# Five and six token buffers in the output stages, a gate row over SyncE's queue, evictions ahead of norm work, and bf16 weights loaded in two parts

**Profiler page.** The page is one execution under the profiler, slowest core; times in us unless marked ns, Lnnn a source line. Parts: engine busy times, 40 slices in busy tenths (PEclk is TensorE's granted clock), DMA queues, the critical chain, the costliest instruction groups (busy, mean ns, idle before and its releaser), DMA issues.

```text
span 1349.8 us, 20310 instructions; the slowest of 8 cores (1320.5 to 1349.8 us)
## 1 busy us (share of the span) xinstructions
PE 922.9 (68%) x6481; PEld 445.9 (33%) x6481; DVE 896.4 (66%) x1401; ACT 862.4 (64%) x1254; POOL 133.9 (10%) x139
## 2 busy tenths in 40 slices
PE   1359967676775678887898378976755557641892
PEld 1234433333342334443444233432222222210341
DVE  2446768888788514454454266655998889888955
ACT  4577779698886714554656343447878887795322
POOL 0100101001010151030000210001022220110000
PEclk9999989798897889998999788998877788776896
DMA  8950122104012195677120988661222211008676
GB/s 286 238 114 5 18 23 25 20 1 44 2 18 23 14 148 52 79 103 84 44 33 1 180 172 224 206 193 16 20 20 20 20 10 10 5 1 201 221 211 225
DMA packets 114136, 112.36 MB, mean 83 GB/s; under 512 B 69040, under 2 KB 91760, under 8 KB 113520
## 3 DMA queue, kind: packets, MB, share of 16 engines
q0 software_dynamic: 81728, 34.61, 22.8%
q1 hardware_dynamic: 32304, 76.44, 18.3%
HBM read 116.77 MB, written 24.15 MB: 104 GB/s over the span
## 4 chain that ended last, share of the span: by engine, by line
PE 30%; DVE 23%; DMA 16%; issue 16%; ACT 12%; POOLq 1%; POOL 1%; DVEq 1%; SPq 1%; ACTq 0%
DVE phase L1315 10%; PE psum L800 8%; PE psum L616 6%; DVE phase L1307 6%; PE psum L904 5%; DMA y_all<-phase 4%; DVE phase L1318 3%; DMA phase<-w_mod 3%; PE psum L668 3%; DMA phase<-w_out_o 2%; DMA phase<-gscr 2%; DMA phase<-xall 2%; ACT phase L1098 2%; DVE persist L1307 1%; ACT persist L997 1%
## 5 line engine op out<-in xcount | busy, mean ns | idle before, releaser
L616 PE MATMUL psum<-persist 128*128 128x512 bf16 x1280 | 325.9, 408 | 125.8 <-ACT phase L1258 93.9
L1307 DVE TENSOR_TENSOR phase<-psum,phase 128x512 f32<-128x512 f32 (+4 forms) x220 | 148.5, 695 | 152.3 <-ACT phase L1181 54.3
L616 PEld LDWEIGHTS psum<-persist 128*128 128x128 bf16 x1280 | 128.7, 104 | 300.9 <-issue 183.2
L800 PE MATMUL psum<-persist 128*128 128x512 bf16 x640 | 152.1, 386 | 28.9 <-POOLq L1935 11.4
L904 PE MATMUL psum<-phase,persist 128*128 128x512 bf16 x640 | 146.1, 387 | 13.6 <-DMA phase<-w_out_o 9.9
L987 ACT ACTIVATE phase<-phase 128x1024 bf16<-128x1024 f32 x60 | 63.3, 1055 | 128.3 <-DVE phase L1307 119.5
L1315 DVE SCALAR_TENSOR_TENSOR phase<-phase,psum 128x128 f32<-128x128 f32 x304 | 105.2, 346 | 38.1 <-PE psum L704 7.2
L1315 DVE SCALAR_TENSOR_TENSOR phase<-psum,persist,phase 128x256 bf16<-128x256 f32 (+4 forms) x131 | 107.2, 863 | 12.7 <-ACT phase L1064 4.0
L1163 ACT ACTIVATE phase<-phase 128x768 bf16<-128x768 f32 (+1 forms) x64 | 50.3, 791 | 92.7 <-DVE phase L1307 90.4
L1315 DVE SCALAR_TENSOR_TENSOR phase<-phase 128x512 bf16<-128x512 f32 (+3 forms) x84 | 96.8, 1183 | 16.8 <-ACT phase L1250 12.2
L1307 DVE TENSOR_TENSOR phase<-phase 128x2560 f32<-128x2560 f32 (+6 forms) x61 | 81.4, 1346 | 28.7 <-ACT phase L1273 26.6
(11 more groups left out here) (146 smaller groups left out, 1398.3 us busy)
## 6 DMA issues: line engine op xcount, KB each, us to landing
phase<-xall SPq DMA_DIRECT2D x20, 1024.0 KB, 13.3
xres<-phase SPq DMA_DIRECT2D x10, 1024.0 KB, 8.9
phase<-xres SPq DMA_DIRECT2D x10, 1024.0 KB, 6.6
y_all<-phase SPq DMA_DIRECT2D x10, 1024.0 KB, 8.6
phase<-w_mod SPq DMA_DIRECT2D x8, 1024.0 KB, 16.9
persist<-w_in_e POOLq DMA_DIRECT2D x32, 256.0 KB, 10.3
persist<-w_mod POOLq DMA_DIRECT2D x11, 512.0 KB, 8.5
phase<-pm SPq DMA_DIRECT2D x4, 1280.0 KB, 8.7
```

The lines of the kernel that those rows point to most:

```text
L616: ins = pe.matmul(out, lhsT=w[:, k, c0:c0 + n], rhs=rhs_of(k), start=k == 0, stop=k == 7)
L800: ins = pe.matmul(bk, lhsT=w[:, k, c0:c0 + 128], rhs=hT_all[:, k, t0:t0 + 512], start=k == 0, stop=k == 7)
L1307: return dve.tensor_tensor(out=out, in0=in0, in1=in1, op=op)
```

**Old kernel.**

| | us |
|---|---|
| median of 3 runs (lowest to highest) | 1344.78 (1342.72 to 1349.61) |
| the profiled execution, its time | 1351.3 |
| its span, slowest core (all cores) | 1349.8 (1320.5 to 1349.8) |
| busy TensorE / VectorE / ScalarE / GpSimd | 922.9 / 896.4 / 862.4 / 133.9 |
| VectorE's wait for the gate row late in the attention, ending at 778.9 | 24.0 |
| TensorE's wait for `w_out_o` ahead of the last stage | 9.9 |
| VectorE's waits for `phase<-xres` (token loads) after 1250, in total | 25.4 |
| last product `persist<-phase` of the recurrence on VectorE ends | 1249.6 |
| VectorE works on the weights (`gated`), then starts its first eviction of the last stage | 1258.6 |
| VectorE's time for one context tile of the last stage | 3.9 |
| TensorE busy in 1300 to 1330 / 1330 to 1350 | 24.84 / 0.00 |

**Computes.**

```python
def even_mixer(h, w_in, w_out, ...):          # layer 0
    ...                                       # HGRN2 recurrence | neighbourhood attention
    y = jnp.concatenate([o_a * silu(g_a), o_b * silu(g_b)], axis=-1)
    return y @ w_out, s_fin, kh, vh

def odd_mixer(h, w_in, w_out, ...):           # layer 1
    xb, g = jnp.split(h @ w_in, 2, axis=-1)
    xc = centred_dwconv(xb, conv_w, conv_b)
    ...                                       # gates, decay a, input u, two linear recurrences
    y = (outs[0] + outs[1]) * silu(g)
    return y @ w_out, finals

for l in range(2):
    shift, scale, gate = adaln(cond, w_mod[l], b_mod[l])
    h = rmsnorm(x, norm_gain[l]) * (1 + scale) + shift
    x = x + gate * mixer_l(h)
y = rmsnorm(x, final_gain)
```

**Patch.**

- The first output stage gets five `xin` buffers (two more, loaded at the end of the attention), the last stage six (three more, loaded once the recurrence's last product is done). Each slot has its own load and store semaphores. Two buffers of the recurrence, `u10` and `a0`, change places; its first users wait for other stores than before.
- The gate row of layer 0 for the latent tokens (`gscr` broadcast to 128 partitions, 512 KB) is issued by SyncE, after the last bias table and ahead of the key and value outputs. Before, GpSimd issued it between the fourth and the fifth block of `w_out_e`.
- In the first output stage ScalarE does `turned` ahead of the wait for the tile's residual and its `rms`, and VectorE does it ahead of `scale` of the tile before.
- The first half of the plain `w_out_o` (2 MB read, to 1 MB of bf16) is loaded after `rg_v` of block 6, the second half after `rg_y` of block 6, as all of it was before.

```diff
@@ -184,7 +184,7 @@
-    RG_AT = dict(xc0=0, u00=2560, a1=5120, a2=7680, xcb=10240, gw0=11520, gw1=11776, gs=12032, xc1=13312, u01=15872, u10=18432, u11=20992, a0=23552, end=26112)
+    RG_AT = dict(xc0=0, u00=2560, a1=5120, a2=7680, xcb=10240, gw0=11520, gw1=11776, gs=12032, xc1=13312, u01=15872, a0=18432, u11=20992, u10=23552, end=26112)
@@ -248,7 +248,7 @@
             L.tmp = at(9216, 1024)
-            L.xin = [at(c0, 2048).rearrange("p (j n) -> p j n", j=2) for c0 in (12032, 15616, 17664)]
+            L.xin = [at(c0, 2048).rearrange("p (j n) -> p j n", j=2) for c0 in (12032, 15616, 17664, 23080, 25128)]
             L.xn = [at(20480 + 512 * n, 512).bitcast(BF16) for n in range(4)]
@@ -261,7 +261,7 @@
             L.fg = at("xc0", 1024, 4096)
-            L.xin = [at(name, 2048).rearrange("p (j n) -> p j n", j=2) for name in ("xc1", "a1", "u01")]
+            L.xin = [at(name, 2048).rearrange("p (j n) -> p j n", j=2) for name in ("xc1", "a1", "u01", "u10", "u11", "a0")]
             L.junk = at("xc1", 512, 2048).bitcast(BF16)
@@ -570,8 +570,12 @@
+    OUT_DEPTH = [5, 6]
+    XIN = ["xin0", "xin1", "xin2", "xraw0", "xraw1", "xraw2"]
+    XST = ["xst0", "xst1", "xst2", "wraw0", "wraw1", "wraw2"]
+
     def out_slot(l, jp):
-        return OUT_PAIRS[l].index(jp) % 3
+        return OUT_PAIRS[l].index(jp) % OUT_DEPTH[l]
@@ -599,9 +603,9 @@
-    def load_bare(e, l):
-
-        for k in range(0, 8, 2):
+    def load_bare(e, l, k0=0, k1=8):
+
+        for k in range(k0, k1, 2):
             src = (w_out_e, w_out_o)[l][k * 128:(k + 2) * 128, :].rearrange("(k p) n -> p k n", p=128)
@@ -1198,10 +1202,10 @@
             for j, i in enumerate(OUT_TILES[l]):
+                if l == 0 and j >= 5 and j % 4 == 1:
+                    turned(p, 1, OUT_TILES[0][j - 5] // 4)
                 q.wait_ge(*sg["out_res"].at((p, i, 1)))
                 rms(p, i, out_x(L, l, i), L.junk, L.stats[:, 2 * i:2 * i + 1])
-                if l == 0 and j >= 5 and j % 4 == 1:
-                    turned(p, 1, OUT_TILES[0][j - 5] // 4)
             if l == 0:
@@ -1215,7 +1219,8 @@
                 if c == 1:
-                    q.wait_ge(*sg["xst0"].at((0, OUT_PAIRS[0][9])))
+                    for n in (5, 8, 9):
+                        q.wait_ge(*sg[XST[n % 5]].at(("st", 0, OUT_PAIRS[0][n])))
                 for s_, cols in ((1, slice(2048, 2560)), (0, slice(0, 2048)))[:1 if c == 0 else 2]:
@@ -1227,12 +1232,9 @@
                 a, u = L.a[(2 * c + d) % 3], L.u[c % 2][d]
-                if c == 0 and d == 0:
-                    for n in (6, 7):
-                        q.wait_ge(*sg[f"okv{n % 2}"].at((plan.index(("attn",)), n)))
-                if c == 0 and d == 1:
-                    for n in (7, 8):
-                        q.wait_ge(*sg[f"xst{n % 3}"].at((0, OUT_PAIRS[0][n])))
+                if c == 0:
+                    n = (7, 6)[d]
+                    q.wait_ge(*sg[XST[n % 5]].at(("st", 0, OUT_PAIRS[0][n])))
                 if 2 * c + d >= 3:
@@ -1621,7 +1623,7 @@
             def add(i):
-                q.wait_ge(*sg[f"xin{out_slot(l, i // 2)}"].at((p, i // 2)))
+                q.wait_ge(*sg[XIN[out_slot(l, i // 2)]].at((p, i // 2)))
                 xt = out_x(L, l, i)
@@ -1667,10 +1669,10 @@
                 add(i)
+                if l == 0 and j >= 5 and j % 4 == 1:
+                    turned(p, 1, tiles[j - 5] // 4)
                 if j >= 1:
                     scale(tiles[j - 1])
-                if l == 0 and j >= 5 and j % 4 == 1:
-                    turned(p, 1, tiles[j - 5] // 4)
             scale(tiles[-1])
@@ -1862,11 +1864,6 @@
                 load_wout(pool, 0, k)
-            q.wait_ge(*sg["at_pv"].at((at_step(3, "P", 0), 1)))
-            q.wait_ge(*sg["at_x"].at(("V", 3, 3)))
-            for slot in range(2):
-                q.wait_ge(*sg[f"gate_out{slot}"].at(AT_GATES[2 + slot]))
-            load_gate(pool, 0, 0, "gate_t0")
             for k in range(4, 8):
@@ -1923,8 +1920,10 @@
                     cast(c + 1)
+            q.wait_ge(*sg["rg_v"].at((6, 1)))
+            load_bare(pool, 1, 0, 4)
             q.wait_ge(*sg["rg_y"].at(6))
-            load_bare(pool, 1)
+            load_bare(pool, 1, 4, 8)
@@ -2003,6 +2002,11 @@
             table(3)
+            q.wait_ge(*sg["at_pv"].at((at_step(3, "P", 0), 1)))
+            q.wait_ge(*sg["at_x"].at(("V", 3, 3)))
+            for slot in range(2):
+                q.wait_ge(*sg[f"gate_out{slot}"].at(AT_GATES[2 + slot]))
+            load_gate(sp, 0, 0, "gate_t0")
             for n in range(8):
@@ -2016,27 +2020,32 @@
             first_x(2)
+            q.wait_ge(*sg["at_y"].at(19))
+            for n in (6, 7):
+                q.wait_ge(*sg[f"okv{n % 2}"].at((p, n)))
+            first_x(3)
+            first_x(4)
...
             jp = OUT_PAIRS[0][n]
-            sp.dma_start(out=lays[po].xin[n], in_=xall[256 * jp:256 * (jp + 1), :].rearrange("(j p) n -> p j n", p=128)).then_inc(*sg[f"xin{n}"].up((po, jp), 16))
+            sp.dma_start(out=lays[po].xin[n], in_=xall[256 * jp:256 * (jp + 1), :].rearrange("(j p) n -> p j n", p=128)).then_inc(*sg[XIN[n]].up((po, jp), 16))
...
-            pairs = OUT_PAIRS[l]
+            pairs, depth = OUT_PAIRS[l], OUT_DEPTH[l]
...
                 jp = pairs[n]
-                if n >= 3:
-                    q.wait_ge(*sg[f"xst{n % 3}"].at((l, pairs[n - 3])))
+                if n >= depth:
+                    q.wait_ge(*sg[XST[n % depth]].at(("st", l, pairs[n - depth])))
                     if l == 0:
-                        q.wait_ge(*sg["xn"].at((p, 2 * pairs[n - 3] + 1)))
+                        q.wait_ge(*sg["xn"].at((p, 2 * pairs[n - depth] + 1)))
                 if l == 1:
-                    q.wait_ge(*sg[f"xst{out_slot(0, jp)}"].at((0, jp)))
-                sp.dma_start(out=L.xin[n % 3], in_=src[256 * jp:256 * (jp + 1), :].rearrange("(j p) n -> p j n", p=128)).then_inc(*sg[f"xin{n % 3}"].up((p, jp), 16))
+                    q.wait_ge(*sg[XST[out_slot(0, jp)]].at(("st", 0, jp)))
+                sp.dma_start(out=L.xin[n % depth], in_=src[256 * jp:256 * (jp + 1), :].rearrange("(j p) n -> p j n", p=128)).then_inc(*sg[XIN[n % depth]].up((p, jp), 16))
@@ -2053,6 +2062,9 @@
                 load(2)
+                q.wait_ge(*sg["rg_y"].at((7, 1)))
+                for n in (3, 4, 5):
+                    load(n)
                 q.wait_ge(*sg["rg_last"].at(0))
@@ -2060,17 +2072,15 @@
                     q.wait_ge(*sg["out_res"].at((p, 2 * jp + 1, 1)))
-                sp.dma_start(out=dst[256 * jp:256 * (jp + 1), :].rearrange("(j p) n -> p j n", p=128), in_=L.xin[n % 3]).then_inc(*sg[f"xst{n % 3}"].up((l, jp), 16))
-                if n + 3 < 10:
-                    load(n + 3)
-            for n in range(7, 10):
-                q.wait_ge(*sg[f"xst{n % 3}"].at((l, pairs[n])))
+                sp.dma_start(out=dst[256 * jp:256 * (jp + 1), :].rearrange("(j p) n -> p j n", p=128), in_=L.xin[n % depth]).then_inc(*sg[XST[n % depth]].up(("st", l, jp), 16))
+                if n + depth < 10:
+                    load(n + depth)
+            for n in range(10 - depth, 10):
+                q.wait_ge(*sg[XST[n % depth]].at(("st", l, pairs[n])))
...
                 q.wait_ge(*sg[f"gate_out{slot}"].at(AT_GATES[6 + slot]))
-            for n in (6, 7):
-                q.wait_ge(*sg[f"okv{n % 2}"].at((plan.index(("attn",)), n)))
...
         sp.dma_start(out=cst, in_=consts).then_inc(*sg["cst"].up(0, 16))
```

**Outcome.** The kernel now needs 1.5% less time.

| | before | changed |
|---|---|---|
| median, us (lowest to highest, 4 runs each) | 1345.19 (1342.72 to 1349.61) | 1326.12 (1321.7 to 1328.04) |
| ratio (95% interval) | | 0.985 (0.9814 to 0.9886) |
| the profiled execution, its time / span of its slowest core | 1351.3 / 1349.8 | 1328.04 / 1326.5 |
| span, mean of the 8 cores of that execution | 1335.4 | 1309.3 |

The change takes 1.5% off, 19 us, and the interval lies clear of 1. The medians of the experiments take in every execution, also single ones in which one die (cores 0 to 3 or 4 to 7) ran longer at a lower clock; the ratios leave those out.

The account below looks back on a forecast made before the run. Where the change acts, transfers were taken to bound the kernel more often than engines. Gate row 8, first output stage 4 and last stage 19 summed to 31 us, less 3 for contention: 1317 us, range 1303 to 1332 us.

Parts of the forecast that it names:

- The last stage: Last output stage: six buffers and early weights let most loads skip waiting for stores; end near 1330 instead of 1350, 19 us.
- The early half of the weights: Last output stage: half the plain weights gone from the 30.70 us rush lets TensorE start at about 1246 instead of 1253.9.
- TensorE's end near 1318: Last output stage: TensorE's products end near 1318, where before they were done near 1325.
- the two earlier terms: Gate row late in the attention, 8 us, and the move of turned tiles in the first output stage, 4 us.
- VectorE's evictions: Last output stage: VectorE still evicts from 1258.6 on, at 3.9 us a context tile.
- The first output stage: ScalarE's earlier move of turned tiles starts about 2 us sooner, cutting TensorE's four waits totalling 5.5 us; 4 us.
- VectorE's half: First output stage: VectorE's half of the move and its later scaling keep part of TensorE's 5.5 us stall.
- the extra buffers: First output stage: they hardly matter, as TensorE isn't held by tokens.
- The gate row: Late attention: VectorE's 24.0 us wait shrinks until w_out_e's first block, landing some 9 us before the row; about 8 us back.
- 3 us had been taken off for contention: Whole kernel: 3 us deducted from the summed 31 us for contention and other waits.

Follow-up runs that it names:

- first profiled run: The profiled execution of the changed kernel's first measurement, nothing altered from the change described; 1328.04 us.
- second measurement: The changed kernel run again with no edit, against the kernel before on the same chip: 1313.66 us, ratio 0.9788.
- four altered kernels: Changed kernel with plain w_out_o in one piece, old eviction order, gate row by GpSimd, or half the plain w_out_e: ratios 0.9857, 0.9835, 0.9789, 0.9745.

**Why the prediction was right in sum, and which steps missed.**

The main cause of the gain is the last output stage. With three token buffers its end was a chain of stores, each issued only when the one before had landed, about 9.5 us a pair of tiles, and the span ran on for 23.3 us behind TensorE's last product; with six it is TensorE's chain, and 9.3 us remain. With the three buffers put back alone the tail was 22.9 us again and the kernel took 1336.51 us, ratio 0.9928 to the kernel before. The whole change had 0.985 and 0.9788 in its two measurements. No run keeps three buffers and moves the loads behind later stores, so how much of the gain needs the buffers, and how much only another order on SyncE's queue, stays open.

**The last stage, forecast at 19 us, the largest term: right.** I expected most loads to stop waiting for stores and TensorE to end the stage. From the end of the first output stage to the end of the span the mean of the cores fell from 453.5 us to 435.3 in the first profiled run (18.2 us) and to 431.3 in the kernel that differed by the gate row's queue alone, where all cores ran the stage at full clock (22.2 us). Of its two parts the early weights work only with the buffers. The early half of the weights does let TensorE start about 7 us sooner, as I said, and with three buffers that is worth nothing (453.7 us). With six buffers it is worth about 6 us: with the weights in one piece TensorE waited 9.5 us for them, and the same stretch took 437.3 us, against 431.3.

**TensorE's end near 1318: the number came out by luck.** I counted it on the time axis of the kernel before, with a start at 1246 and 72 us of products, and took the 12 us of the two earlier terms off only in the sum. With them it should have started near 1234 and ended near 1306. On the slowest core it started at 1236.6 and ended at 1317.6: the products took 81 us instead of 72, because cores 4 to 7 were granted 0.81 to 0.94 of the full 2.4 GHz. I hadn't allowed for another clock in a stage that had shown 1.00 on all cores behind its first 10 us. This is the term that was missing from the sum: 80.8 - 72.2 = 8.6 us on the slowest core. With six buffers TensorE sets the end, so there the clock goes straight into the time. VectorE's evictions, which I expected to hold TensorE, hardly did: 1.5 us at full clock, with the gate row by GpSimd.

**The first output stage, forecast at 4 us: right in kind, too small.** It gave 6.7 us. Putting the move of the turned tiles behind the norm work again brought TensorE's wait for ScalarE back (5.6 us in four, against 5.5 before) and the stage to 88.6 us, so the order carries nearly all of it, 5.5 us. I had kept part of the stall for VectorE's half; TensorE waited 2.5 us for that half in the changed kernel and had waited 2.2 us before, so nothing of the 5.5 us moved there. That the extra buffers hardly matter here agrees: 1.2 us is left for them, less than the cores of one run differ by.

**The gate row, forecast at 8 us: wrong.** I set its worth by VectorE's next need, the first block of `w_out_e`, which I put some 9 us ahead of the row. The failed step was that nothing else stood behind the row. On the slowest cores VectorE did go on 4.9 us sooner (its wait fell from 24.0 to 19.1 us; the block landed after 27.3 us instead of 23.1), and then waited 9.7 us for ScalarE, which had itself waited 12.5 us and 4.5 us for stores of keys to free its two staging buffers. The output stage started about 1 us earlier in the mean. With the row issued by GpSimd again, VectorE waited 22.2 us for it and the stage started 0.7 to 1.4 us later, no more. With 2 MB of the competing weight reads left out, the stage started 4.1 us earlier. So the row was not what the stage waited for; bytes were in part, and the key stores are the likeliest rest, which no run changes.

**The sum.** I forecast 28 us. The steps at full clock give 1 + 7 + 22 = 30 us, and the second measurement gave 28.8 (1342.45 to 1313.66). The first gave 19.1, with the low clock in the last stage of its profiled run. That the forecast met the second so closely has luck in it: the gate row gave 7 us less than forecast, the two output stages 6 us more, and 3 us had been taken off for contention. Why the clock falls in some executions stays open. The kernel before and four altered kernels showed 1.00 in that stage, behind its first 10 us, on all eight cores; with three buffers put back, TensorE paused between pairs and some cores fell to 0.74 to 0.88 for 10 us, though the median product still took 379 ns. So the two profiled runs of the changed kernel don't show whether it is more prone to the low clock. That clock accounts for most of the difference between the two measurements only if the executions without a profile had it too. Their traces aren't there. Their spans only hint at it: in all four executions of the first measurement cores 4 to 7 took 5.4 to 17.8 us longer in the mean than cores 0 to 3, in the three without a profile of the second it was -7.2 to 2.0 us.

**What to carry to other kernels.**

Where a chain of waits shows one store after another with only the issue of a load between, look at what the queue waits for between them, and count what is left when the chain goes: here 22 us, with the early weights, until TensorE's products stood end to end. A part of a change may be worth nothing alone: the early weights gave 0 us with three buffers and 6 us with six. And a long wait for one transfer among many on a full queue need not be worth its length (here 24.0 us of wait gave about 1 us); look at what its engine needs next, and at what the other engines wait for in the same stretch.

**What the runs showed of the hardware.**

- TensorE's granted clock stood at 0.81 to 0.94 in the last stage of some cores, and the median product took 435 to 437 ns instead of 379. The 0.81 is neither the 1.2 nor the full 2.4 GHz level. On the slowest core of the changed kernel the clock was back at 1.00 for a whole 10 us only at the stage's end (1310 to 1320 us). The Trainium skill, page "TensorE: Matmul & The Clock Gate", section "Part 1: The HAM clock gate", describes a peak-current limit that takes a whole die to 13/16, 0.8125, of the clock once three of its cores run dense matmuls. The 0.81 agrees with its level, and in the first profiled run all four cores of one die had it. In the second, cores 6 and 7 had it while cores 4 and 5 of the same die ran at 1.00 from 1270 to 1280 us (48 products in 10 us on core 4, times from each core's own start), which does not agree with a whole die; nor do the profiled run of the kernel before and those of four altered kernels, where the eight cores ran this stage's products at 1.00 behind its first 10 us.
- A 512 KB row over SyncE's queue landed in 8.8 us beside blocks of the same size on GpSimd's queue that took 31.5 us, in the same stretch. The blocks were no quicker without the row in their queue (29.4 us with it).
